# The normalising factor of nine residual adds: kept in a PSUM bank or in SBUF

### What does this kernel compute?

```python
def rms_norm(x, gain):
    xf = x.astype(jnp.float32)
    y = xf * lax.rsqrt(jnp.mean(xf * xf, axis=-1, keepdims=True) + RMS_EPS)
    return (y * gain.astype(jnp.float32)).astype(x.dtype)
...
x = x + rms_norm(merged @ w_out[i], norm_mix_post[i])
h = rms_norm(x, norm_ffn_pre[i])
ff = (jax.nn.silu(h @ w_ffn_gate[i]) * (h @ w_ffn_up[i])) @ w_ffn_down[i]
x = x + rms_norm(ff, norm_ffn_post[i])
e = (p[i] @ w_ple_proj[i]) * jax.nn.sigmoid(x @ w_ple_gate[i])
x = x + rms_norm(e, norm_ple[i])
```

### What does the change do?

The factor of the nine residual adds is written by the Exp into `rstd[:, 0, :]`, which lies in SBUF and already holds the result of the Ln, and no longer into the PSUM bank 6. The two multiplications read it from there. No instruction is added, removed or moved, and no wait changes.

```diff
         SS_BANK, SS_BANK2 = bank[7], bank[6]
-        POST_RSTD = bank[6]
...
                 link(nc.scalar.activation(r, ps[:, 0:width], ACT.Ln, bias=EPS, scale=1.0 / features))
-                to = POST_RSTD[:, 0:width] if ss_stage in SPLIT_LATER else r
-                nc.scalar.activation(to, r, ACT.Exp, scale=-0.5).then_inc(rms_ready, 1)
+                nc.scalar.activation(r, r, ACT.Exp, scale=-0.5).then_inc(rms_ready, 1)
...
                         nc.vector.scalar_tensor_tensor(out=sg[:, m % 2, :], in0=src[:, m, :], scalar=g(gain, m),
-                                                       in1=POST_RSTD[:, :], op0=ALU.mult, op1=ALU.mult).then_inc(post_ready, 1)
+                                                       in1=rstd[:, 0, :], op0=ALU.mult, op1=ALU.mult).then_inc(post_ready, 1)
...
                     ins = nc.vector.scalar_tensor_tensor(out=sg[:, m % 2, :], in0=src[:, m, :], scalar=g(gain, m),
-                                                         in1=POST_RSTD[:, :], op0=ALU.mult, op1=ALU.mult)
+                                                         in1=rstd[:, 0, :], op0=ALU.mult, op1=ALU.mult)
```

### What does the profiler show before the change?

How to read it: one execution, slowest core, us unless ns; L and a number is a source line. 1 busy time by engine, 2 the same in 40 slices (tenths; PEclk the granted TensorE clock), 3 DMA queues, 4 the chain that set the end, 5 groups by cost and what they waited for, 6 DMA issues and landing times. The chain is left out here.

```text
span 3058.0 us, 34797 instructions
## 1 busy us (share of the span) xinstructions
PE 2881.0 (94%) x12356; PEld 2224.1 (73%) x12356; DVE 1513.2 (49%) x2229; ACT 1072.5 (35%) x1631; POOL 449.9 (15%) x283
## 2 busy tenths in 40 slices
PE   6998999899999899899999999989999998899998
PEld 4885567688887688546777888767677677578886
DVE  4356684433324534758444333354668735553333
ACT  4234433332223433443333222342443333432221
POOL 1010011311112301001121111230011113121101
PEclk9999999999999899999999999999999899999999
DMA  3221012222222222101222223222232122122232
GB/s 122 98 87 56 14 43 82 83 96 97 96 99 95 77 86 94 56 14 56 69 83 86 97 98 104 97 69 97 69 109 85 42 69 83 42 83 96 96 104 89
DMA packets 37047, 245.80 MB, mean 80 GB/s; under 512 B 4144, under 2 KB 5168, under 8 KB 7984
## 3 DMA queue, kind: packets, MB, share of 16 engines
q1 hardware_dynamic: 33600, 239.09, 22.9%
q10 hardware_dynamic: 3312, 4.93, 0.5%
HBM read 241.91 MB, written 2.10 MB: 80 GB/s over the span
## 5 line engine op out<-in xcount | busy, mean ns | idle before, releaser
L505 PE MATMUL bank<-h_hi,w_hi 128*128 128x512 f32 x2152 | 863.6, 401 | 39.3 <-DVE h_lo L1403 28.3
L507 PE MATMUL bank<-h_hi,w_lo 128*128 128x512 f32 x2152 | 844.7, 393 | 0.0
L506 PE MATMUL bank<-h_lo,w_hi 128*128 128x512 f32 x2152 | 844.7, 393 | 0.0
L1320 DVE TENSOR_TENSOR w_lo<-raw,w_hi 128x2048 fp32r<-128x2048 f32 x225 | 520.1, 2312 | 559.9 <-ACT w_hi L924 384.6
L505 PEld LDWEIGHTS bank<-h_hi,w_hi 128*128 128x128 f32 x2152 | 407.9, 190 | 149.0 <-issue 33.6
L507 PEld LDWEIGHTS bank<-h_hi,w_lo 128*128 128x128 f32 x2152 | 408.0, 190 | 86.4
L506 PEld LDWEIGHTS bank<-h_lo,w_hi 128*128 128x128 f32 x2152 | 408.3, 190 | 86.0 <-issue 4.6
L924 ACT ACTIVATE w_hi<-raw 128x2048 fp32r<-128x2048 f32 x137 | 261.8, 1911 | 313.5 <-PE bank L507 303.6
L505 PE MATMUL bank<-a_hi,w_hi 128*128 128x512 f32 x528 | 205.4, 389 | 0.0
L506 PE MATMUL bank<-a_lo,w_hi 128*128 128x512 f32 x528 | 205.4, 389 | 0.0
L507 PE MATMUL bank<-a_hi,w_lo 128*128 128x512 f32 x528 | 205.4, 389 | 0.0
(11 more groups left out here) (352 smaller groups left out, 3998.6 us busy)
## 6 DMA issues: line engine op xcount, KB each, us to landing
raw<-in_stream SPq DMA_DIRECT2D x226, 1024.0 KB, 4.9
x<-in_xT SPq DMA_DIRECT2D x2, 1024.0 KB, 11.8
out_T<-x ACTq DMA_DIRECT2D x8, 256.0 KB, 2.1
p_f<-in_pT ACTq DMA_DIRECT2D x2, 512.0 KB, 3.7
memf<-in_memT ACTq DMA_DIRECT2D x1, 1024.0 KB, 5.5
cst_sb<-in_cst ACTq DMA_DIRECT2D x1, 411.5 KB, 6.1
pos_i<-in_pos ACTq DMA_DIRECT2D x1, 258.0 KB, 8.7
vec<-in_vec ACTq DMA_DIRECT2D x2, 26.0 KB, 1.8
```

The source lines that it names most:

```text
L505: nc.tensor.matmul(ps, wh, xh, start=start, stop=False)
L506: nc.tensor.matmul(ps, wh, xl, start=False, stop=False)
L507: return nc.tensor.matmul(ps, wl, xh, start=False, stop=stop)
L1320: nc.vector.tensor_tensor(w_lo[s][:, :], raw[s][:, :], w_hi[s][:, :].bitcast(F32), ALU.subtract).then_inc(lo_ready, 1)
```

### How fast was the old version?

| | |
|---|---|
| median of three runs | 3060.02 us (3059.8 to 3060.46) |
| profiled execution | 3059.8 us, span 3058.0 us |
| TensorE busy (PE) | 2881.0 us, 94% |
| VectorE busy (DVE) | 1513.2 us, 49% |
| ScalarE busy (ACT) | 1072.5 us, 35% |
| GpSimd busy (POOL) | 449.9 us, 15% |

### What was predicted before the run?

VectorE and GpSimd, taking turns on x and sg, set the pace while TensorE waits in the nine residual adds. Terms of 14, 2 and 5 us were summed to about 20 us, 3080 us; forecast 3079 us, between 3067 and 3091.

### Did it help?

The edit cost 0.94% of the run time.

The kernel with the factor in SBUF took 3087.57 us, the median of four runs (3087.01 to 3089.44); the kernel before, beside it, 3059.91 us. The ratio is 1.0094, 95% interval 1.0082 to 1.0107: about 28 us slower. The profiled execution after has a span of 3080.3 us, against 3058.0 us before and of 3085.2 to 3087.6 us in the four timed executions after.

The account below looks back on a forecast made before the run.

Parts of the forecast that it names:

- neighbours that already read both inputs from SBUF beside GpSimd: Residual adds: an all-SBUF multiplication takes 0.74 us at best, 1.75 us in the median; the low part takes 1.10 us.
- 0.45 us per collision: Residual adds: an all-SBUF VectorE operation and a GpSimd add hold each other up by about 0.45 us.
- strongest way to no loss: Multiplication and add take turns, the colliding part under TensorE's work on the first tiles; 3060 us; within 0.2% given 0.07.
- The price of a tile: In post, a second collision raises a tile from 1.69 to about 2.1 us; eight tiles give 3.4 us.
- the term of 14 us: Four post passes feeding a projection at once: TensorE waits for the last tile's h_lo, losing about 14 us together.
- The passes beside the small projection: Two passes beside the small projection: most of the loss is hidden, 2 us together.
- The shared passes: post_shared: the odd product collides with the add, about 0.4 us per pair; four pairs, three passes, 5 us, all exposed.
- The Exp's new target: The Exp writing the factor to SBUF instead of PSUM changes nothing that counts.

### Why was the prediction right, and where a step of it missed?

**The main cause.** The time rose from 3059.9 to 3087.6 us, 27.4 us of it in the nine residual adds by the traces, because VectorE's product, with both tensors in SBUF, can no longer run in the shadow of GpSimd's add, which reads SBUF too. Before, with the factor in PSUM, the product took 0.73 us beside the add; after, 1.75 us in the median. Where GpSimd's adds were moved to VectorE, the kernel took 3075.05 us with the factor in PSUM and 3075.77 us with it in SBUF: the place of the operand then made no difference that can be seen, and over the nine passes one of 0.6 us. The Trainium skill states this in "SBUF — State Buffer", section "Who interferes with whom": a VectorE instruction with two SBUF inputs contends with a GpSimd instruction that reads SBUF, one with at most one, outside the 2-port modes, does not, and issue order decides which of the two is blocked. The traces here agree, with 0.73 and 1.75 us beside the add.

**Direction and size.** The prediction said slower, 3079 us with a range to 3091 us; measured were 3087.57 us. Its terms add up to 21 us (14, 2 and 5), not to the 20 it wrote nor the 19 of its forecast; they measured 14.7, 6.1 and 6.5 us. It recognised the conflict by neighbours that already read both inputs from SBUF beside GpSimd (a median of 1.75 us for 0.74 us at best), and the changed product shows just that median; the price it set, 0.45 us per collision, was another matter. Its strongest way to no loss was that the product and the add fall into turns under TensorE's own work. They did fall into turns, but not under that work: TensorE's idle time in the four passes that feed a projection rose from 34.2 to 45.9 us.

**The price of a tile: wrong, and right for the pass by luck.** The prediction saw two collisions per tile, each costing about 0.45 us, so 2.1 us for 1.69 us. Measured were 2.34 us, and only one of VectorE's operations is stretched: the product waits for the add (1.76 us), and the low part has 0.74 us, within 3 ns of its shortest time. What was lost is an overlap. Before, GpSimd set the pace with its adds back to back, 1.27 us each plus 0.43 us behind the low part, and the product lay wholly under the add. After, low part, add and product follow one another, and about a whole product, 0.65 us, is added to the tile; GpSimd idles 0.63 us ahead of each add. Eight tiles were to give 3.4 us; the four passes that feed a projection grew by 3.67 to 3.70 us each. That is less than 8 x 0.65 = 5.2 us: of the eight steps from the first product to the last low part, in the first of the four passes, five grew by 0.6 to 0.7 us, the two at the start by 0.44 us together, and the one behind the splitting of a weight not at all (1.32 and 1.33 us). So the term of 14 us measured 14.7 us because a price too low met a number of tiles too high.

**The passes beside the small projection: this step failed.** The projection that TensorE runs meanwhile does not read `x`, and the prediction took most of the loss as hidden behind it, 2 us for both passes, without working that out. With the factor in SBUF in these two passes alone the passes grew by 2.29 and 2.32 us, 4.6 us together; the kernel took 3065.48 us, 6 to 7 us more than before, and the remainder lies outside the two passes. From the first product's start to the last one's end the first of them took 16.22 us for 12.99 us, and of these 3.2 us TensorE lost 2.2 us. Most was not hidden, because VectorE hands back the PSUM banks of that projection, in its program order between the products: TensorE's two waits for them grew from 0.53 and 1.51 us to 1.58 and 2.68 us. In the trace of the full change the two passes cost 6.1 us, of which about 1.5 us came in the first of them, where the granted clock over the pass was 0.94 for 1.00.

**The shared passes: right in size, wrong in form.** About 0.4 us per pair of tiles was predicted and 0.46 us measured (3.01 us for 2.55 us); twelve pairs give 5.5 us, for 5 us predicted, and the trace shows 6.5 us over the three passes, the second of which saw a lower clock. The form was again another: it is not the odd product that is stretched, which starts first, but GpSimd's add behind it (1.71 us for 1.27 us) and then VectorE's add behind that (1.64 us for 1.20 us).

**The Exp's new target** was rightly left out: it takes 0.63 us with its result in SBUF for 0.60 us into PSUM, nine times in all.

**What stays open.** The passes sum to 27.4 us in the traces and the timed medians differ by 27.7 us. That they agree so closely is partly chance, as outside the passes the same instructions took 5.1 us less in the one execution and 1.0 to 7.4 us more in those of the experiments, where TensorE spent more time at the lower of its two clocks. The largest piece is an attention stretch of the third block: 45.30 us at a granted clock of 0.74 before, 45.17 us with only the four feeding passes changed, and 50.45 to 51.04 us at 0.59 to 0.60 in the other four traces. Why the clock falls there in one run and less in another was not tried.

### What carries over to other kernels?

When VectorE and GpSimd work in parallel on tiles in SBUF, one operand of VectorE's instruction placed in PSUM can take it out of GpSimd's way; the test is whether the same form of instruction has a median far above its shortest time in the lines of the profile (in the kernel before, a multiplication with both tensors in SBUF stood at 1752 ns for 742 ns). Price such a change as an overlap that is lost or won on the cycle of the two engines, whole instructions in turn, and not as a slower instruction. And before a loss is called hidden under other work, look at who returns that work's buffers: if it is the delayed engine, in its program order, much of the loss comes through (here 2.2 of 3.2 us).

### What did the runs show that was not expected?

Once the product takes turns with GpSimd's add, handing GpSimd part of the work loses time: with the factor in SBUF the kernel took 3075.77 us with all adds on VectorE, and 3087.57 us with GpSimd making most of them (the nine passes were 10.2 and 27.4 us longer than before); with the factor in PSUM GpSimd's help was worth 16.5 us (3058.55 against 3075.05 us), 9.6 us of it in the nine passes. And in these traces whoever starts first wins: a low part that started 0.16 us ahead of an add kept its 0.74 us and made the add 0.46 us longer, while a product issued in the midst of an add ended 0.55 us after it.
